# Eight more first-layer tiles inside the gate matrix's building, gathered rows dealt 1.75 to a tile

## The chip, the core and the metric

One core of a Trainium2 chip runs the whole kernel. The metric is the device time of one execution in microseconds (us), and a kernel is judged by the median of several executions.

## The reference

A decoder layer on 512 tokens of 1024 numbers, all in float32: RWKV-7 time mixing and dilated attention side by side, then a PEER feed-forward layer with product keys. The change lies in the last one. For each token the query of each of 8 heads picks 16 of 16384 experts; an expert is one row of `u_tab` and one of `v_tab`:

```python
def eval_block(args):
    xc, ec, gc = args
    u = u_tab[ec]
    act = jax.nn.gelu(jnp.einsum('cd,chkd->chk', xc, u), approximate=False)
    return jnp.einsum('chk,chkd->cd', act * gc, v_tab[ec])
...
h = h + peer_ffn(rms_norm(h, norm_ffn[layer]), ...)
return rms_norm(h, norm_final)
```

## The kernel before, in words

Three of the four blocks of 128 tokens (384 tokens) get their experts densely: all 16384 experts are computed in 128 **tiles** of 128 experts, and a gate matrix of 384 tokens by 16384 experts, which is zero where an expert was not picked, multiplies the hidden values. The fourth block of tokens gets its 8 x 16 = 128 picks by gathers: for each pick one block of 128 rows of `u` and one of 128 rows of `v`, each 128 x 1024.

*A tile's first layer* (`hidden` in the tensor block, L2328) is 24 matmuls of 384 columns: 8 pieces of the inner dimension, three passes each (`three_pass`, L192 to L194), since both sides are split in a high and a low part. ScalarE makes the high part `u_hi` (L2110), VectorE the low part `u_lo` (L2219), two buffers each; SP loads the raw tile `wq_raw` (L2028, four buffers), where the load of a tile waits for the `u_lo` of the tile four before. ScalarE applies the gelu. *The second layer* (`outputs`, L2352) is 18 matmuls of 512 columns that add into six banks of PSUM; it needs `v_hi` (ScalarE, L2191), `v_lo` (VectorE, L2283), the gated hidden values (L2279) and their parts `a_hi` (L2193) and `a_lo` (L2286).

The first layers of 34 tiles are computed in the routing stage, and their hidden values stored in `hidden_ahead`. `experts` (L1921), the function that the change is in, has three stretches:

1. *The building* of the gate matrix, 48 steps of 8 tokens. A step (`place`, L2338) is 8 matmuls of a one-hot matrix of rows with one of gated columns. VectorE makes the columns and the rows of even steps (`one_hot`, L2227 and L2230), ScalarE the rows of odd ones (`mark_rows`, L2116 and L2119); ScalarE takes the result to `gate_stage` (L2130), and POOL stores it every 8 steps (L2084). Behind each odd step PE does the first layer of one further tile; its hidden values go to `hidden_ahead` too (`run_ahead` L2138, `store` L2142). These are tiles 1 to 24, and tile 0 lies ahead of the first step.
2. Tiles 25 to 29 in the same way, with no steps. So `NMID` = 30 tiles are computed ahead here, and `NAHEAD` = 34 + 30 = 64 in all.
3. *The last stage*, 128 tiles: the first `NLATE` = 64 with both layers, then the 64 whose hidden values SP reads back (`load_hidden`, L2042; this is the tail). Beside them run the gathers. They are dealt to the tiles by `steps_before(n)`: step i is the dot product of gathered block i of `u` (L2237) and, if i >= 24, the addition of gathered block i-24 of `v` to `h` (`combine`, L2250). The steps number 128 + 24 = 152.

The orders are written out by hand, one program for each engine, and semaphores couple them. VectorE's order within a tile of the last stage: `u_lo`, the tile's dot products, gating, `v_lo`, `a_lo`, the tile's combinations. POOL issues in turn the gather of `u` block i, which waits for dot product i-3, and of `v` block i-24, which waits for combination i-27 (three buffers each). PE's order: first layer of tile n, second layer of tile n-1. At the end ScalarE squares the rows of the gathered block behind the last combination (`act.wait_ge(s_sum, NSEL)`, L2197), and the final norm follows (L2296 to L2312).

```python
def steps_before(n):
    if n <= NLATE:
        return n * 5 // 3
    return min(NLATE * 5 // 3 + (n - NLATE) * 3 // 4, NSEL + LAG)
```

Of the kernel before, what the change touches and what calls it, by code (L numbers as in the profile page):

```python
# [57 lines left out]
NSW = TD // SW  # L58
NSEL = PH * TOPK
NEARLY = 34  # L60
NMID = 30
NAHEAD = NEARLY + NMID
NLATE = NKEY - NAHEAD

# [1856 lines left out]
def experts(nc, S, dram):  # L1921
# [3 lines left out]
    UR, SB = RQ, len(ROUTE_TILES)  # L1925
# [4 lines left out]
    LAG = TOPK + 8  # L1930
    BATCH = TOPK
    Q = 8
    R = 3
    NSTEP = TD // Q
    PER = SW // Q
    with ExitStack() as ctx:
        def sb(name, shape, dt=F32):
# [50 lines left out]
        tab = S.tab  # L1988
        NH = NMID + NLATE

# [7 lines left out]
        def steps_before(n):  # L1998

            if n <= NLATE:  # L2000
                return n * 5 // 3
            return min(NLATE * 5 // 3 + (n - NLATE) * 3 // 4, NSEL + LAG)

        def low_done(m):


            return s_ulo, m - 1

        def by_act(r):
            return r % 2 == 1  # L2010

        def route_stored(eng):

# [8 lines left out]
        @block.sync  # L2022
        def _(sp):
            def load_u(m):
                if m >= UR and m < NH:
                    if m - UR >= 2:
                        sp.wait_ge(*low_done(m - UR))
                    sp.dma_start(u_raw[:, (SB + m) % UR, :], dram["u_t"][:, NEARLY + m, :]).then_inc(  # L2028
                        s_u[(SB + m) % UR], 16)

            def load_v(n):
                if n >= VR:
                    sp.wait_ge(s_vlo, n - VR + 1)
                sp.dma_start(v_raw[:, n % VR, :], dram["v"][:, tile_of(n), :]).then_inc(s_v[n % VR], 16)

            def load_gates(g):
                if g >= GR:
                    sp.wait_ge(s_gated, GN * (g - GR + 1))
                j = tile_of(GN * g)
                sp.dma_start(gates[:, g % GR, :, :, :], dram["gates_in"][:, :, j:j + GN, :]).then_inc(s_g[g % GR], 16)  # L2040

            def load_hidden(n):  # L2042
                m = n - NLATE
                if m >= HR:
                    sp.wait_ge(s_gated, n - HR + 1)
                sp.dma_start(ahead[:, m % HR, :], dram["hidden"][m]).then_inc(s_back[m % HR], 16)

            for r in range(NSTEP):
                if r % 2 == 1:
                    load_u(r // 2 + UR)  # L2050
            sp.wait_ge(s_used, NSTEP)
            for m in range(NSTEP // 2 + UR, NMID + UR):
                load_u(m)
                if m == NMID:
                    for n in range(VR - 1):
                        load_v(n)
            for e in range(2):
                written(sp, e)
            load_gates(0)
            route_stored(sp)  # L2060
            for k in range(HR):
                sp.wait_ge(s_store[k], 16 * len(range(k, NMID, HR)))
            for n in range(NKEY):
                if n % GN == 0 and n + GN < NKEY and n < NLATE - 2:
                    load_gates(n // GN + 1)
                load_u(NMID + UR + n)
                if NLATE <= n + 2 < NKEY:
                    load_hidden(n + 2)
                if n + VR - 1 < NKEY:
                    load_v(n + VR - 1)  # L2070
                if n % GN == 0 and n + GN < NKEY and n >= NLATE - 2:
                    load_gates(n // GN + 1)
            for i, t in enumerate((GT, *range(GT))):
                for d in range(2):
                    w = slice(d * T, (d + 1) * T)
                    sp.wait_ge(s_sc, 2 * i + d + 1)
                    sp.dma_start(dram["out"][t * P:(t + 1) * P, w], S.h[:, t, w]).then_inc(s_out, 16)
            sp.wait_ge(s_out, 32 * TT)

        @block.gpsimd  # L2080
        def _(pool):
            for s in range(NSW):
                pool.wait_ge(s_taken, PER * (s + 1))
                pool.dma_start(dram["gates"][s], stage[s % 2][:, :, :]).then_inc(s_written[s % 2], 16)  # L2084
            pool.wait_ge(s_used, NSTEP)
            written(pool, 0)
# [18 lines left out]
        def _(act):  # L2105
# [56 lines left out]
            store(0)  # L2162
            for r in range(NSTEP):
                take_gates(r)
                if by_act(r + 2) and r + 2 < NSTEP:
                    mark_rows(r + 2)
                if r % 2 == 1:
                    m = r // 2 + 1
                    run_ahead(m)
                    split_u(m + 2)  # L2170
                    store(m)
            for m in range(NSTEP // 2 + 1, NMID):
                run_ahead(m)
                split_u(m + 2)
                store(m)
# [36 lines left out]
        def _(dve):  # L2212
            v = nc.vector

            def split_u(m):
                if m < NH:
                    dve.wait_ge(s_uhi, m - 1)
                    dve.wait_ge(s_h, m - 1)
                    v.tensor_tensor(u_lo[:, m % 2, :], u_raw[:, (SB + m) % UR, :], u_hi[:, m % 2, :].bitcast(F32),  # L2219
                                    ALU.subtract).then_inc(s_ulo, 1)  # L2220
# [32 lines left out]
            v.tensor_scalar(minus_row[:, 0:TD], tab[:, 0, 0:TD], -1.0, None, ALU.mult).then_inc(s_minus, 1)  # L2253
            for r in range(NSTEP):
                one_hot(r)
                if r % 2 == 0 and r >= 2:
                    split_u(r // 2 + 1)
            for m in range(NSTEP // 2 + 1, NMID + 1):
                split_u(m)
            written(dve, 0)  # L2260
            for n in range(NKEY):
# [7 lines left out]
                if n < NLATE:  # L2269
                    dve.wait_ge(s_gelu, NMID + n + 1)  # L2270
                    hidden = act_g[:, p, :]
                else:
                    m = n - NLATE
                    dve.wait_ge(s_alo, n - 1)
                    dve.wait_ge(s_back[m % HR], 16 * (m // HR + 1))
                    hidden = ahead[:, m % HR, :]
# [49 lines left out]
        @block.tensor  # L2326
        def _(pe):
            def hidden(m):  # L2328
                if m >= 2:
                    pe.wait_ge(*low_done(m))  # L2330
                    pe.wait_ge(s_gelu, m - 1)
                for k in range(KT):
                    w = slice(k * P, (k + 1) * P)
                    last = three_pass(nc, S.ps[:, m % 2, 0:TD], u_hi[:, m % 2, w], u_lo[:, m % 2, w],
                                      S.xn_hi[:, k, 0:TD], S.xn_lo[:, k, 0:TD], k == 0, k == KT - 1)
                last.then_inc(s_h, 1)

            def place(r):  # L2338
                if by_act(r):
                    pe.wait_ge(s_rows_act, r // 2 + 1)  # L2340
                else:
                    pe.wait_ge(s_rows, r // 2 + 1)
                if r >= R:
                    pe.wait_ge(s_taken, r - R + 1)
                for q in range(Q):
                    pe.wait_ge(s_cols, Q * r + q + 1)
                    b, at = divmod(q * P, T)
                    last = nc.tensor.matmul(S.ps[:, 2 + 2 * (r % R) + b, at:at + P], rows[r % R][:, q, :],  # L2348
                                            cols[r % R][:, q, :], start=True, stop=True)
                last.then_inc(s_used, 1)  # L2350

            def outputs(n, tokens=range(GT)):  # L2352
                if tokens[0] == 0:
                    pe.wait_ge(s_vlo, n + 1)
                    pe.wait_ge(s_alo, n + 1)
                if n == 0:
                    pe.wait_ge(s_taken, NSTEP)
                p = n % 2
                for t in tokens:
                    x = slice(t * P, (t + 1) * P)  # L2360
                    for d in range(2):
                        w = slice(d * T, (d + 1) * T)
                        last = three_pass(nc, S.ps[:, out_bank(t, d), :], a_hi[:, p, x], a_lo[:, p, x],
                                          v_hi[:, p, w], v_lo[:, p, w], n == 0, n == NKEY - 1)
                        if n == NKEY - 1:
                            last.then_inc(s_last, 1)
                if n < NKEY - 1 and tokens[-1] == GT - 1:
                    last.then_inc(s_o, 1)

            hidden(0)  # L2370
            for r in range(NSTEP):
                place(r)
                if r % 2 == 1:
                    hidden(r // 2 + 1)
            for m in range(NSTEP // 2 + 1, NMID):
                hidden(m)
            for n in range(NKEY):
                if n < NLATE:
                    hidden(NMID + n)
                if 0 < n < NKEY - 1:  # L2380
                    outputs(n - 1)
            outputs(NKEY - 2, range(0, GT - 1))
            outputs(NKEY - 1, range(0, 1))
            outputs(NKEY - 2, range(GT - 1, GT))
            outputs(NKEY - 1, range(1, GT))
# [154 lines left out]
```

## Time and profile before

| | |
|---|---|
| median of 3 runs | 1646.18 us (1642.42 to 1646.26) |
| the profiled execution | 1644.21 us, span of the core 1642.1 us |
| PE busy | 1613.8 us, 98% |
| weight loads busy | 1433.1 us, 87% |
| VectorE (DVE) busy | 1288.7 us, 78% |
| ScalarE (ACT) busy | 701.9 us, 43% |
| GpSimd (POOL) busy | 597.9 us, 36% |
| DMA | 384.51 MB, mean 234 GB/s |

The busy times are of one profiled execution. PE is matmuls and PEld their weight loads, which overlap; matmuls overlap each other as well, so the pace of matmuls is read from starts and not from durations. Line numbers are those of the kernel before; in the changed kernel the same lines stand up to six further down.

### The profile page before, as it was taken

Reading aid. Unit: us, or ns where it says so; the run is one execution under the profiler, and the core shown is the slowest. Engines: PE = TensorE matmul, PEld = TensorE weight load, DVE = VectorE, ACT = ScalarE, POOL = GpSimd, SP = SyncE. Lnnn points to the kernel's source line nnn. Section 1 sums busy time; section 2 is a strip of 40 time slices with the busy share of each in tenths; the row PEclk is TensorE's granted clock in tenths of the full one; section 3 lists DMA queues with packets and bytes.
Section 4 is the critical chain, followed back from the end, with each engine's and each line's share of the span. In section 5 each row is a group of like instructions: output and inputs, shape, how many; then the busy total and the mean of one; then the engine's idle time right before and its main releaser. Section 6 shows DMA issues by size and latency. Waiting matters only on the chain.

```text
span 1642.1 us, 28184 instructions
## 1 busy us (share of the span) xinstructions
PE 1613.8 (98%) x10843; PEld 1433.1 (87%) x10843; DVE 1288.7 (78%) x2665; ACT 701.9 (43%) x1175; POOL 597.9 (36%) x400
## 2 busy tenths in 40 slices
PE   9999999999999999999999999999999999999997
PEld 7877589888889999999989999999899998888886
DVE  5647676884999987888546678888898899997777
ACT  5234542343333347888733333333333333333334
POOL 3100054203557761000012255666466565442110
PEclk9999999999999999999999999999999999999999
DMA  7332010133343453765697799999999999999994
GB/s 264 103 99 56 1 54 4 40 131 98 101 139 126 140 175 116 276 222 196 241 374 260 281 316 372 331 357 370 352 361 339 372 360 369 413 410 352 326 316 154
DMA packets 130724, 384.51 MB, mean 234 GB/s; under 512 B 12704, under 2 KB 53920, under 8 KB 129568
## 3 DMA queue, kind: packets, MB, share of 16 engines
q1 hardware_dynamic: 83216, 210.18, 36.4%
q0 software_dynamic: 37728, 159.40, 25.8%
q10 hardware_dynamic: 9648, 13.14, 2.2%
q8 instruction: 86, 1.41, 0.4%
q14 instruction: 46, 0.38, 0.1%
HBM read 340.73 MB, written 39.85 MB: 232 GB/s over the span
## 4 chain that ended last, share of the span: by engine, by line
PE 44%; DMA 8%; POOL 4%; DVE 3%; issue 2%; ACT 1%; SPq 0%; DVEq 0%; ACTq 0%
PE ps L192 13%; PE ps L193 13%; PE ps L194 13%; DMA u_selected<-in_u_rows,expert_index 6%; PE ps L2348 5%; POOL v_selected L2100 2%; POOL u_selected L2091 1%; DMA wq_raw<-in_u_t 1%; DVE h L2250 1%; DVE v_lo L2283 0%; DVE a_lo L2286 0%; DVE u_lo L2219 0%; DVE hidden L2279 0%; DVE h L2305 0%; DVE dot_products L2237 0%
## 5 line engine op out<-in xcount | busy, mean ns | idle before, releaser
L192 PE MATMUL ps<-v_hi,a_hi 128*128 128x512 f32 x768 | 299.3, 390 | 2.6 <-DVE a_lo L2286 2.2
L193 PE MATMUL ps<-v_lo,a_hi 128*128 128x512 f32 x768 | 298.8, 389 | 0.0
L194 PE MATMUL ps<-v_hi,a_lo 128*128 128x512 f32 x768 | 298.7, 389 | 0.0
L2100 POOL DMA_INDIRECT v_selected<-in_v,expert_index x128 | 186.6, 1458 | 272.4 <-DVE h L2250 255.1
L192 PE MATMUL ps<-xn_hi,u_hi 128*128 128x384 f32 (+1 forms) x768 | 260.3, 339 | 5.2 <-DVE u_lo L2219 2.4
L194 PE MATMUL ps<-xn_hi,u_lo 128*128 128x384 f32 (+1 forms) x768 | 257.8, 336 | 0.0
L193 PE MATMUL ps<-xn_lo,u_hi 128*128 128x384 f32 (+1 forms) x768 | 257.7, 336 | 0.0
L2091 POOL DMA_INDIRECT u_selected<-in_u_rows,expert_index x128 | 179.7, 1404 | 153.4 <-DVE hidden_selected L2237 124.1
L2283 DVE TENSOR_TENSOR v_lo<-wout_raw,v_hi 128x1024 fp32r<-128x1024 f32 x128 | 156.6, 1223 | 70.5 <-ACT v_hi L2191 69.9
L2191 ACT ACTIVATE v_hi<-wout_raw 128x1024 fp32r<-128x1024 f32 x128 | 135.3, 1057 | 154.4 <-PE ps L194 154.4
L2237 DVE CUSTOM_DVE_ANT_0 dot_products<-u_selected,xn_tok 128x1024 bf16<-128x1024 f32 x128 | 154.4, 1222 | 38.0 <-DMA u_selected<-in_u_rows,expert_index 37.8
L192 PEld LDWEIGHTS ps<-v_hi,a_hi 128*128 128x128 f32 x768 | 144.1, 188 | 31.9 <-DVE v_lo L2283 3.9
L1698 POOL TENSOR_TENSOR wq_lo<-wq_raw,wq_hi 128x1024 fp32r<-128x1024 f32 x48 | 121.2, 2528 | 138.9 <-ACT wq_hi L1746 138.9
L194 PEld LDWEIGHTS ps<-v_hi,a_lo 128*128 128x128 f32 x768 | 144.1, 188 | 29.8
L193 PEld LDWEIGHTS ps<-v_lo,a_hi 128*128 128x128 f32 x768 | 144.1, 188 | 27.6
L2250 DVE SCALAR_TENSOR_TENSOR h<-v_selected,act_selected,h 128x1024 f32<-128x1024 f32 x128 | 164.1, 1282 | 5.0 <-DMA v_selected<-in_v,expert_index 1.9
L2219 DVE TENSOR_TENSOR u_lo<-wq_raw,u_hi 128x1024 fp32r<-128x1024 f32 x92 | 112.4, 1222 | 54.6 <-ACT u_hi L2110 54.6
L192 PEld LDWEIGHTS ps<-xn_hi,u_hi 128*128 128x128 f32 x768 | 144.2, 188 | 9.2 <-issue 3.7
L2184 ACT ACTIVATE hidden<-ps 128x384 f32<-128x384 f32 x64 | 31.4, 491 | 270.9 <-PE ps L194 270.9
L193 PEld LDWEIGHTS ps<-xn_lo,u_hi 128*128 128x128 f32 x768 | 144.3, 188 | 2.6
L194 PEld LDWEIGHTS ps<-xn_hi,u_lo 128*128 128x128 f32 x768 | 144.2, 188 | 0.3
L192 PE MATMUL ps<-xn_hi,wq_hi 128*128 128x384 f32 (+1 forms) x384 | 137.0, 357 | 0.0
(333 smaller groups left out, 3032.4 us busy)
## 6 DMA issues: line engine op xcount, KB each, us to landing
wq_raw<-in_u_t SPq DMA_DIRECT2D x128, 512.0 KB, 4.9
wout_raw<-in_v SPq DMA_DIRECT2D x128, 512.0 KB, 7.2
gate_matrix<-gate_stage POOLq DMA_DIRECT2D x6, 4096.0 KB, 13.3
gates<-gate_matrix SPq DMA_DIRECT2D x32, 768.0 KB, 9.0
win_raw<-in_win_t SPq DMA_DIRECT2D x25, 512.0 KB, 3.9
mixed<-hidden_ahead SPq DMA_DIRECT2D x64, 192.0 KB, 7.7
wq_raw<-in_wq_t SPq DMA_DIRECT2D x16, 512.0 KB, 3.6
hidden_ahead<-hidden_route ACTq DMA_DIRECT2D x34, 192.0 KB, 2.0
```

Of the source, the lines that this page charges most:

```text
L192: nc.tensor.matmul(out, w_hi, m_hi, start=first, stop=False)
L193: nc.tensor.matmul(out, w_hi, m_lo, start=False, stop=False)
L194: return nc.tensor.matmul(out, w_lo, m_hi, start=False, stop=last)
L1698: st.do(pool.tensor_tensor(w_lo[:, n % SPL, :], raw[:, n % RQ, :], w_hi[:, n % SPL, :].bitcast(F32), ALU.subtract), s_lo)
L2091: pool.indirect_dma_start(u_sel[:, i % GB, :], None, u_rows, bass.IndirectOffsetOnAxis(S.expert[:, i:i + 1], 0)).then_inc(s_usel[i % GB], 16)
L2100: pool.indirect_dma_start(v_sel[:, k % GB, :], None, v_rows, bass.IndirectOffsetOnAxis(S.expert[:, k:k + 1], 0)).then_inc(s_vsel[k % GB], 16)
L2191: act.activation(v_hi[:, n % 2, :], v_raw[:, n % VR, :], ACT.Copy).then_inc(s_vhi, 1)
L2219: v.tensor_tensor(u_lo[:, m % 2, :], u_raw[:, (SB + m) % UR, :], u_hi[:, m % 2, :].bitcast(F32), ALU.subtract).then_inc(s_ulo, 1)
L2237: v.tensor_tensor_reduce(products[:, i % 2, :], u_sel[:, i % GB, :], S.xn_tok[:, :], 1.0, 0.0, ALU.mult, ALU.add, h_sel[:, i:i + 1]).then_ ...
L2250: v.scalar_tensor_tensor(S.h[:, GT, :], v_sel[:, k % GB, :], a_sel[:, k:k + 1], S.h[:, GT, :], ALU.mult, ALU.add).then_inc(s_sum, 1)
L2283: v.tensor_tensor(v_lo[:, p, :], v_raw[:, n % VR, :], v_hi[:, p, :].bitcast(F32), ALU.subtract).then_inc(s_vlo, 1)
L2348: last = nc.tensor.matmul(S.ps[:, 2 + 2 * (r % R) + b, at:at + P], rows[r % R][:, q, :], cols[r % R][:, q, :], start=True, stop=True)
```

## The change

`NMID` grows from 30 to 38, so `NAHEAD` from 64 to 72, and `NLATE` shrinks from 64 to 56. In the building a first-layer tile no longer follows every odd step, but the steps r with r % 8 in (1, 2, 4, 5, 7): five in eight steps, 30 in all, and tiles 31 to 37 follow the last step. On VectorE the `u_lo` of such a tile now stands behind the one-hot rows of its own step, where it stood one step earlier. The tiles of the last stage with both layers get 7/4 steps of the gathers each where they had 5/3, the others 3/4 as before.

```diff
-NMID = 30
+NMID = 38
...
+    WITH_TILE = [r for r in range(NSTEP) if r % 8 in (1, 2, 4, 5, 7)]
+    NWITH = len(WITH_TILE)
...
             if n <= NLATE:
-                return n * 5 // 3
-            return min(NLATE * 5 // 3 + (n - NLATE) * 3 // 4, NSEL + LAG)
+                return n * 7 // 4
+            return min(NLATE * 7 // 4 + (n - NLATE) * 3 // 4, NSEL + LAG)
...
+        def tile_after(r):
+
+            return WITH_TILE.index(r) + 1 if r in WITH_TILE else 0
...
-            for r in range(NSTEP):
-                if r % 2 == 1:
-                    load_u(r // 2 + UR)
+            for m in range(UR, NWITH + UR):
+                load_u(m)
             sp.wait_ge(s_used, NSTEP)
-            for m in range(NSTEP // 2 + UR, NMID + UR):
+            for m in range(NWITH + UR, NMID + UR):
                 load_u(m)
...
-                if r % 2 == 1:
-                    m = r // 2 + 1
+                m = tile_after(r)
+                if m:
                     run_ahead(m)
                     split_u(m + 2)
                     store(m)
-            for m in range(NSTEP // 2 + 1, NMID):
+            for m in range(NWITH + 1, NMID):
...
                 one_hot(r)
-                if r % 2 == 0 and r >= 2:
-                    split_u(r // 2 + 1)
-            for m in range(NSTEP // 2 + 1, NMID + 1):
+                if tile_after(r) >= 2:
+                    split_u(tile_after(r))
+            for m in range(NWITH + 1, NMID + 1):
                 split_u(m)
...
                 place(r)
-                if r % 2 == 1:
-                    hidden(r // 2 + 1)
-            for m in range(NSTEP // 2 + 1, NMID):
+                if tile_after(r):
+                    hidden(tile_after(r))
+            for m in range(NWITH + 1, NMID):
                 hidden(m)
```

ScalarE in the building, before: two steps' results are taken (L2130), the rows of a step marked (L2116, L2119), and one tile finished (gelu L2138, `u_hi` L2110, store L2142), and so on.

```order
L2130 ACTIVATE gate_stage<-ps 128x128x8 x2
L2116 ACTIVATE wout_raw<-consts_late,mixed 128x128 x8
L2119 ACTIVATE wout_raw<-wout_raw 128x1024
L2138 ACTIVATE mixed<-ps 128x384
L2110 ACTIVATE u_hi<-wq_raw 128x1024
L2142 DMA hidden_ahead<-mixed 128x384
```

The same place of the change, where the lines are five further down:

```order
L2135 ACTIVATE gate_stage<-ps 128x128x8
L2143 ACTIVATE mixed<-ps 128x384
L2115 ACTIVATE u_hi<-wq_raw 128x1024
L2147 DMA hidden_ahead<-mixed 128x384
L2135 ACTIVATE gate_stage<-ps 128x128x8
L2121 ACTIVATE wout_raw<-consts_late,mixed 128x128 x8
L2124 ACTIVATE wout_raw<-wout_raw 128x1024
L2135 ACTIVATE gate_stage<-ps 128x128x8
L2143 ACTIVATE mixed<-ps 128x384
L2115 ACTIVATE u_hi<-wq_raw 128x1024
L2147 DMA hidden_ahead<-mixed 128x384
```

Here a tile stands behind an even step alone, and the next one two steps later.

VectorE at the end of the last stage, before: the last three tiles with their gating (L2279), `v_lo` (L2283) and `a_lo` (L2286), the last combination (L2250), and the first operation of the final norm (L2296).

```order
L2250 SCALAR_TENSOR_TENSOR h<-v_selected,act_selected,h 128x1024
L2279 TENSOR_TENSOR hidden<-mixed,gates 128x384
L2283 TENSOR_TENSOR v_lo<-wout_raw,v_hi 128x1024
L2286 TENSOR_TENSOR a_lo<-hidden,a_hi 128x384
L2279 TENSOR_TENSOR hidden<-mixed,gates 128x384
L2283 TENSOR_TENSOR v_lo<-wout_raw,v_hi 128x1024
L2286 TENSOR_TENSOR a_lo<-hidden,a_hi 128x384
L2296 SCALAR_TENSOR_TENSOR o_ss<-o_ss 128x1
```

The same place of the change:

```order
L2284 TENSOR_TENSOR hidden<-mixed,gates 128x384
L2288 TENSOR_TENSOR v_lo<-wout_raw,v_hi 128x1024
L2291 TENSOR_TENSOR a_lo<-hidden,a_hi 128x384
L2255 SCALAR_TENSOR_TENSOR h<-v_selected,act_selected,h 128x1024
L2284 TENSOR_TENSOR hidden<-mixed,gates 128x384
L2288 TENSOR_TENSOR v_lo<-wout_raw,v_hi 128x1024
L2291 TENSOR_TENSOR a_lo<-hidden,a_hi 128x384
L2255 SCALAR_TENSOR_TENSOR h<-v_selected,act_selected,h 128x1024
L2301 SCALAR_TENSOR_TENSOR o_ss<-o_ss 128x1
```

Each of the last two tiles has a combination behind it now, the very last `a_lo` too.

## Rows read from the trace of the kernel before

**Rows 1.** Windows: the building's period, the gathers' dense stretch, the tail.
```profile
core 0: us, PE busy (x) PEld busy (x) DVE busy (x) ACT busy (x) POOL busy (x), PEclk, DMA share, GB/s
660.90:691.80 30.90, 30.90 (x227) 30.90 (x226) 25.83 (x73) 27.05 (x53) 0.58 (x1) 1.00 0.62 230
...
1050.00:1250.00 200.00, 198.51 (x1007) 181.01 (x1006) 171.58 (x215) 69.18 (x97) 124.93 (x80) 1.00 0.95 355
1370.00:1490.00 120.00, 120.00 (x531) 99.34 (x531) 113.56 (x156) 45.27 (x60) 54.16 (x40) 1.00 1.04 411
```

**Rows 2.** Waits of the weight loads, 810 us to the end: total, times, longest.
```profile
PEld ps L192 <- DVE v_lo L2283: 3.9, 4, 1.8
PEld ps L192 <- DVE u_lo L2219: 2.7, 1, 2.7
```

**Rows 3.** Waits of VectorE, from 850 to 950 and from 1050 to 1250 us.
```profile
DVE hidden L2279 <- ACT hidden L2184: 15.9, 10, 2.4
...
DVE dot_products L2237 <- DMA u_selected<-in_u_rows,expert_index: 21.0, 10, 4.1
DVE v_lo L2283 <- ACT v_hi L2191: 1.3, 3, 0.7
```

**Rows 4.** Groups of VectorE from 1054.6 to 1245.3 us.
```profile
L2237 DVE CUSTOM_DVE_ANT_0 dot_products<-u_selected,xn_tok 128x1024 bf16<-128x1024 f32 x38 | 46.0, 1224 | 21.0 <-DMA u_selected<-in_u_rows,expert_index 21.0
```

**Rows 5.** Order in time of VectorE and ScalarE, start of the last stage.
```profile
847.18 0.55 DVE L2286 TENSOR_TENSOR a_lo<-hidden,a_hi 128x384 fp32r<-128x384 f32 x1
...
876.52 0.55 DVE L2286 TENSOR_TENSOR a_lo<-hidden,a_hi 128x384 fp32r<-128x384 f32 x1
...
884.78 0.55 DVE L2286 TENSOR_TENSOR a_lo<-hidden,a_hi 128x384 fp32r<-128x384 f32 x1
...
881.22 0.49 ACT L2184 ACTIVATE hidden<-ps 128x384 f32<-128x384 f32 x1 [5.47 <-PE ps L194]
```

**Rows 6.** All waits, from 1050 to 1370 us: the one of the weight loads.
```profile
PEld ps L192 <- DVE v_lo L2283: 2.4, 2, 1.8
```

**Rows 7.** Chain that ended last, building: start, duration of two steps.
```profile
629.98 3.57 PE ps L2348 x32
637.71 3.57 PE ps L2348 x32
```

**Rows 8.** Order in time of VectorE, the last tiles.
```profile
1614.62 0.55 DVE L2286 TENSOR_TENSOR a_lo<-hidden,a_hi 128x384 fp32r<-128x384 f32 x1
...
1618.70 0.55 DVE L2286 TENSOR_TENSOR a_lo<-hidden,a_hi 128x384 fp32r<-128x384 f32 x1
1619.17 1.28 DVE L2250 SCALAR_TENSOR_TENSOR h<-v_selected,act_selected,h 128x1024 f32<-128x1024 f32 x1
```

**Rows 9.** Groups of instructions, the building's period from 660.9 to 691.8 us.
```profile
L2219 DVE TENSOR_TENSOR u_lo<-wq_raw,u_hi 128x1024 fp32r<-128x1024 f32 x4 | 4.9, 1226 | 5.1 <-ACT u_hi L2110 5.1
L2110 ACT ACTIVATE u_hi<-wq_raw 128x1024 fp32r<-128x1024 f32 x4 | 4.2, 1048 | 0.0
```

**Rows 10.** DMA issues of the page: count, size, median us to landing.
```profile
wq_raw<-in_u_t SPq DMA_DIRECT2D x128, 512.0 KB, 4.9
...
gate_matrix<-gate_stage POOLq DMA_DIRECT2D x6, 4096.0 KB, 13.3
gates<-gate_matrix SPq DMA_DIRECT2D x32, 768.0 KB, 9.0
...
hidden_ahead<-mixed ACTq DMA_DIRECT2D x30, 192.0 KB, 3.6
```

**Rows 11.** Chain that ended last, behind the building.
```profile
822.77 17.73 DMA wq_raw<-in_u_t
```

**Rows 12.** Landings of the `u` gathers: 1050 to 1250 us, then 1370 to 1490.
```profile
DMA to landing us min/median/max: 6.0/8.7/12.5
...
DMA to landing us min/median/max: 6.7/7.8/9.1
```

**Rows 13.** Chain that ended last, the end.
```profile
1626.10 1.22 ACT u_selected L2151 x4
...
1628.88 1.42 DVE h L2305 x2
```

## Prediction

> **What bounds the kernel now.** I read the windows first, then the waits, then the order in time of the engines that wait. In the stretch of the gate matrix's building, and in two stretches of the last stage, the reader is to see PE busy for nearly the whole of each window and a clock of 1.00 [rows 1]. So this kernel is bound by TensorE almost everywhere, and moving TensorE's work about can gain only where it idles. Its idle time after 810 us is small: its weight loads wait 3.9 us for `v_lo` and 2.7 us for `u_lo` [rows 2].
>
> Behind PE comes a second limit. In the last stage each tile brings 5/3 steps of a gathered `u` row block (a dot product) and a gathered `v` row block (added to `h`). Early in the stage VectorE waits for ScalarE's gelu, which waits for PE: 15.9 us in 100. From 1050 to 1250 us that is gone: it waits 21.0 us for gathers to land and only 1.3 us behind ScalarE [rows 3]. There VectorE is not held by PE; it runs as fast as the gathers let it. Its steps: from 1054.6 to 1245.3 us, where a dot product begins right behind either end, there are 38 [rows 4], so 190.7 / 38 = 5.02 us a step. PE would want 5/3 steps in a tile of 8.27 us (`a_lo` at 876.52 and 884.78 [rows 5]), which is 4.96. The gathers are just at their limit already, and PE lost 2.4 us there and shortly after [rows 6].
>
> **The moved tiles.** In the building, two gate steps take 3.57 us and the next pair begins 7.73 us after the last [rows 7]; a first-layer tile between them takes PE 7.73 - 3.57 = 4.16 us. In the last stage a tile with its first layer takes 8.27 us, and one without takes 4.08 (`a_lo` at 1614.62 and 1618.70 [rows 8]), so there a first layer takes 4.19. Eight of them move: 8 x (4.16 - 4.19) = -0.2 us, which I count as **nothing**. Six lie beside gate steps and two behind the last; the arithmetic is the same.
>
> This needs the building to stay PE's. In one period of eight steps (30.9 us) ScalarE is busy 27.05 us and VectorE 25.83 [rows 1]. The period grows by 4.16 to 35.1 us; ScalarE gets one more gelu and one more `u_hi` (0.49 and 1.05 us), VectorE one more `u_lo` (1.23) [rows 5, 9]: 28.6 and 27.1 of 35.1 us, less tight than before. The waits in order: `u_lo` of a tile now stands right behind the one-hot rows of its own step, but its `u_hi` hangs on the tile two earlier, and there are always another tile and at least three gate steps between, 4.16 + 3 x 1.79 = 9.5 us, while ScalarE's whole work for two steps and a tile is now 27.05 / 4 = 6.8 us. It fits. On SP's queue eight more loads of `u` (512 KB) go ahead of its wait for the last gate step, each behind the `u_lo` of four tiles before; ScalarE's queue gets eight more stores of 192 KB, and SP reads them back in the last stage. The building moves 4096 + 5 x 704 KB in 35.1 us, 222 GB/s against 230 now. POOL's gate stores come every 35.1 us instead of 30.9 and land in 13.3 [rows 10]. All that costs nothing.
>
> **The start of the last stage.** Now the load of `u` issued at 822.77 lands 17.73 us later [rows 11], in a pile of the last gate store, three gathers and three `v` loads, and PE waits 2.7 us. With seven tiles instead of five behind the building, the same load is issued some 8 us later after the gate store, whose 13.3 us are then over, and so are the gathers. I take the **2.7 us as gained** (bounds: 0 and 2.7).
>
> **The gathers, 1.75 to a tile.** PE still wants a tile in 8.27 us, so a step every 4.73 us, where 5.02 was the best that they did. The bytes of a tile: `u` 512, `v` 512, gates 768 / 4 and 5/3 x 1024 KB of gathers, a gathered block being as large as a tile of `u` [rows 10], 2.99 MB; at the pace of 5.02 a step a tile takes 8.37 us, 357 GB/s, and the window has 355 [rows 1]. With 1.75 steps it is 3.08 MB; at 355 GB/s a tile takes **8.67 us**. From the steps alone it is 1.75 x 5.02 = 8.79. The lower bound is 8.27, where the gathers are no limit. I take 8.67, since the fixed work of a tile on VectorE (three subtractions and the gating) is now spread over more steps: 0.40 us lost a tile.
>
> How many tiles: the first `v` steps come with step 24, tile 14. Before, VectorE lost its waits on ScalarE at about 1050 us; the stage's first `a_lo` was at 847.18 [rows 5], so that was tile 24. With 5% more demand I put it at **tile 20**, and 56 - 20 = 36 tiles lose 14.4 us (32 to 42 tiles: 12.8 to 16.8). VectorE has a lead to give up first: a tile's first layer ends at 881.22, its `a_lo` at 884.78 + 0.55 = 885.3, and PE asks for that 4.08 + 4.16 later, at 889.5 [rows 5]: 4.1 us. So **+10.3 us**, and the waits of now go into it: **-2.4 us**. What is late next is `v_lo` and `a_lo`, in front of the second-layer product; behind VectorE's wait for a gather stand its gating and both subtractions.
>
> The order also gets tighter. POOL issues `u` of step j only behind `v` of step j-25, and that one waits for the combination of step j-28, four steps back. In the pattern 1, 2, 2 one dot product in five is the second of its tile and hangs on the last combination two tiles back; in 1, 2, 2, 2 it is two in seven.
>
> The rule that speaks most against the change is in the Trainium skill (HBM Reference, Specifications (TRN2)): about 358 GB/s effective per core. The row of the tail, 411 GB/s, disagrees with it for this kernel, which runs on one core [rows 1]; the same section allows about 425 to a core that streams alone. By 358 the tile would take an estimated 8.60 us.
>
> **The tail**, tiles without a first layer, has 72 instead of 64 with the same 0.75 steps each. Dot products run through 40 of them instead of 30, so the stretch of 411 GB/s lasts some 163 us instead of 120. In that stretch there is no wait for a gather in VectorE's list, landings are 6.7 / 7.8 / 9.1 us, and PE is whole [rows 1, 12]. 0 us.
>
> **The end.** 98 + 54 = 152 steps end exactly in tile 127; now the last combination is at 1619.17, two tiles before the end [rows 8]. In the changed order one stands behind the very last `a_lo` (two tiles of 4.08 us behind the one at 1618.70, over at 1627.3). ScalarE's squares of the gathered token tile wait for it; they start at 1626.10 now, and would at 1627.3 + 1.2 + 0.1 = 1628.6. Everything behind, root, scaling (1628.88), adding, is one chain without a wait for PE [rows 13]: **+2.6 us** (bounds 0 and 2.6).
>
> **The sum.** The profiled execution took 1644.21 us for a span of 1642.1: 1644.2 - 2.7 - 2.4 + 10.3 + 2.6 = **1652.0 us**. The median of the runs shown, 1646.18, is 2.0 above that execution and their lowest 1.8 below it, so I leave the figure there. A difference under 0.3% (4.9 us) can't be told from none.
>
> **The rivals.**
> (a) *The gathers keep up.* Landings fall to those of the tail, 7.8 us against 8.7 from 1050 to 1250 [rows 12], the demand at PE's pace being 372 GB/s and the tail having carried 411. For it: PE lost only 2.4 us. Against: 38 steps in a row without a hold by PE were slower than 4.73. The point that decides is a step of 4.73 us. It gives 1644.2 - 2.7 - 2.4 + 2.6 = 1641.7 us, the same.
> A lone gather of 512 KB is an estimated 2.0 + 1.2 = 3.2 us by the Trainium skill's fit (DMA: Bandwidth & Descriptors, Anatomy of one DMA), which would make this rival certain; the rows with 6.0 / 8.7 / 12.5 us under load disagree.
> (b) *As (a), and the last combination is early enough*, its cost being hidden by something that I missed: 1639.1, faster. The chain at the end speaks against.
> (c) *A pile-up.* Every microsecond by which landings grow comes back about once in two tiles, since a chain of four steps holds one landing: at 1 us more, 0.5 us a tile, so 0.90 x 36 - 4.1 = 28.3 and 1670.0 us. Against: the bandwidth of the window is no higher than before.
> (d) *The building starves*: `u_lo` behind the one-hot rows of its step comes late 0.5 to 1 us in each of 30 tiles, 1657 to 1672 us with the rest as in (a). The change doesn't keep PE full then, which is what moving tiles there presumes. The busy shares speak against.
>
> **The numbers.** Forecast 0.42, of it 0.09 with so little loss that it is within 0.3%; (a) 0.36; (b) 0.08; (c) 0.11; (d) 0.03. Slower: 0.33 + 0.11 + 0.03 = 0.47; same 0.45; faster 0.08. Both signs are near, so the range goes from 1640 to 1664; it leaves out most of (c) and the lower half of (b). The forecast's own range is 1645 to 1660.
>
> **What would show it.** Right: two gate steps and a tile still 7.73 us in the building; no wait for `u_lo` of 2.7 us at the stage's start; between tiles 20 and 56 `a_lo` every 8.6 to 8.8 us, PE idle behind `a_lo` and `v_lo` by some 10 us, waits for `u_selected` over 35 us; 4.08 us in the tail; squares at the end 1.3 us behind the last `a_lo`. Wrong: `a_lo` at 8.27 throughout, or PE idle in the building.

## The result, and the profile after

The change makes the kernel slower: 1661.57 us median of 4 runs against 1644.82 of the kernel before, ratio 1.0108 (95% interval 1.0092 to 1.0124). The profiled execution has a span of 1658.4 us against 1642.1, 16.3 more; it is the one compared below.

The windows of the changed kernel: one period of the building, the dense stretch of the last stage, the tail (columns as in [rows 1]).

```profile
670.00:705.10 35.10, 35.10 (x250) 35.10 (x249) 27.10 (x74) 28.51 (x55) 0.57 (x1) 1.00 0.60 223
...
1080.00:1280.00 200.00, 194.12 (x973) 175.87 (x972) 171.76 (x216) 67.45 (x96) 128.04 (x81) 0.99 0.96 356
1370.00:1490.00 120.00, 119.39 (x525) 97.57 (x524) 112.87 (x155) 45.52 (x59) 58.28 (x44) 1.00 1.04 410
```

The building is as full as before, with VectorE 27.1 and ScalarE 28.5 us busy of 35.1. In the dense stretch PE has lost 5.9 us of 200, where it had lost 1.5 [rows 1]. A stretch of eight gate steps with its five tiles takes 35.09 us everywhere in the building; with four tiles it took 30.93, so a moved tile costs 4.16 us there.

The waits of the weight loads from 850 us to the end, and the waits of VectorE from 1080 to 1280 us:

```profile
PEld ps L192 <- DVE v_lo L2288: 16.5, 9, 3.5
PEld ps L192 <- issue: 2.2, 7, 0.5
PEld ps L192 <- DVE u_lo L2224: 1.3, 1, 1.3
```

```profile
DVE dot_products L2242 <- DMA u_selected<-in_u_rows,expert_index: 26.5, 14, 3.7
```

PE waits 16.5 us for `v_lo`, where it was 3.9 [rows 2]. And VectorE has one kind of wait left in the dense stretch: it is never held by PE any more, only by the `u` gathers.

The pace of the dense stretch, from the order in time of VectorE: `a_lo` of tile 16 and the dot product in front of the gating of tile 55, the last tile with a first layer:

```profile
1005.87 0.55 DVE L2291 TENSOR_TENSOR a_lo<-hidden,a_hi 128x384 fp32r<-128x384 f32 x1
...
1341.34 1.22 DVE L2242 CUSTOM_DVE_ANT_0 dot_products<-u_selected,xn_tok 128x1024 bf16<-128x1024 f32 x1 [3.26 <-DMA u_selected<-in_u_rows,expert_index]
1342.49 0.08 DVE L2242 DVE_READ_ACCUMULATOR2_ANT hidden_selected<- 128x1 f32 x1
1342.49 0.55 DVE L2284 TENSOR_TENSOR hidden<-hidden,gates 128x384 f32<-128x384 f32 x1
1342.96 1.22 DVE L2288 TENSOR_TENSOR v_lo<-wout_raw,v_hi 128x1024 fp32r<-128x1024 f32 x1
1344.09 0.55 DVE L2291 TENSOR_TENSOR a_lo<-hidden,a_hi 128x384 fp32r<-128x384 f32 x1
```

`a_lo` of tile 55 begins at 1344.09, so 39 tiles took 338.2 us, 8.67 us each; PE's own pace is 8.27. The groups of VectorE between a dot product at 1012.1 and the one at 1341.3 count the steps:

```profile
L2242 DVE CUSTOM_DVE_ANT_0 dot_products<-u_selected,xn_tok 128x1024 bf16<-128x1024 f32 x67 | 81.4, 1221 | 42.4 <-DMA u_selected<-in_u_rows,expert_index 42.3
```

67 steps in 329.2 us are 4.91 us a step (8.67 / 1.75 gives 4.95), where PE wanted 4.73.

The end, from the chain that ended last: the last `a_lo`, the last combination, the squares, the scaling [rows 13].

```profile
1640.53 0.55 DVE a_lo L2291
1641.08 1.21 DVE h L2255
...
1642.31 1.34 ACT u_selected L2156 x4
...
1645.20 1.41 DVE h L2310 x2
```

From here on I give PE's idle time as the sum of what the distance of two matmuls' starts has above its usual value (0.227 us in the second layer, 0.173 in the first). "End" is the time from the start of the last matmul to the end of the span. The dense stretch is the tiles with both layers, and it ends where the second layer of the last of them starts. The figures are good to a few tenths of a us.

| us | before | after | change |
|---|---|---|---|
| idle at the stage's start (the 40 us up to its first second layer) | 3.5 | 1.6 | -1.9 |
| idle in the dense stretch | 2.7 | 15.9 | +13.2 |
| idle in the tail | 0.1 | 1.5 | +1.4 |
| end | 9.2 | 11.9 | +2.7 |
| the rest of the span | | | +0.9 |

Of the rest, 1.7 us are a cost of the longest wait. PE waits 3.2 us for tile 55, and behind the wait the granted clock is the lower of its two levels (1.2 GHz): 0.50. Seven of the next matmuls start about 0.43 us apart instead of 0.227. The same follows the wait of 2.5 us that ends at 1208.6. Windows of the change, the second wait and what follows each of the two:

```profile
1208.70:1212.10 3.40, 3.40 (x8) 2.69 (x9) 3.30 (x3) 1.02 (x2) 1.93 (x1) 0.50 1.00 325
1341.60:1344.70 3.10, 0.12 (x1) 0.00 (x0) 3.10 (x6) 1.58 (x3) 0.00 (x0) 1.00 1.02 407
1345.20:1348.60 3.40, 3.40 (x10) 2.61 (x9) 3.30 (x4) 0.53 (x1) 2.18 (x2) 0.50 0.91 279
```

In the kernel before, the clock is 1.00 from 848 to 1636 us. The 1.6 us lost at 1208.7 are inside the 15.9, since VectorE set the pace there. Against the 1.7 us, the building begins 1.3 us earlier in the change (its first gate step at 628.5 instead of 629.8 us), behind stages that no edit touches. What is left is some 0.5 us.

### The profile page after: what moved, and what is told of

It is laid out like the page before. It is cut to its first block, busy times and chain, and to the rows that moved or that the text cites. A ratio compares the mean times of both kernels' runs of the same rounds, so it can differ in the third digit from the quotient of the medians.

```text
span 1658.4 us, 28200 instructions
## 1 busy us (share of the span) xinstructions
PE 1617.3 (98%) x10843; PEld 1435.8 (87%) x10843; DVE 1288.0 (78%) x2665; ACT 703.8 (42%) x1175; POOL 599.3 (36%) x400
## 4 chain that ended last, share of the span: by engine, by line
PE 33%; DMA 14%; DVE 7%; POOL 4%; issue 3%; ACT 0%; DVEq 0%; ACTq 0%
DMA u_selected<-in_u_rows,expert_index 10%; PE ps L192 9%; PE ps L194 9%; PE ps L193 9%; PE ps L2353 5%; DMA mixed<-hidden_ahead 4%; POOL v_selected L2105 3%; DVE h L2255 2%; POOL u_selected L2096 1%; DVE v_lo L2288 1%; DVE a_lo L2291 1%; DVE hidden L2284 1%; DMA hidden_ahead<-mixed 1%; DVE dot_products L2242 1%; DVE u_lo L2224 0%
## 5 line engine op out<-in xcount | busy, mean ns | idle before, releaser
L192 PEld LDWEIGHTS ps<-v_hi,a_hi 128*128 128x128 f32 x768 | 144.9, 189 | 46.8 <-DVE v_lo L2288 16.5
L194 PE MATMUL ps<-xn_hi,wq_lo 128*128 128x384 f32 (+1 forms) x384 | 136.2, 355 | 0.0
## 6 DMA issues: line engine op xcount, KB each, us to landing
gate_matrix<-gate_stage POOLq DMA_DIRECT2D x6, 4096.0 KB, 15.6
```

The costliest lines, as they stand in the source:

```text
L192: nc.tensor.matmul(out, w_hi, m_hi, start=first, stop=False)
L194: return nc.tensor.matmul(out, w_lo, m_hi, start=False, stop=last)
```

## The experiments

Three theories. **R**, the ring: each gather has three buffers, and POOL issues a `u` gather only behind a `v` gather that waits for the combination four steps back; four steps can't be done faster than one landing plus the work between, and that gives some 4.9 to 5.0 us a step. **W**, the width: the DMA carries no more than about 355 GB/s of this mix, so a tile's bytes set 8.67 us. **M**: the cost lies in the moved tiles. R and W both gave 8.67 us ahead of the result, so the agreement of that number shows neither.

The chain that ended last, from 1175 to 1198 us, shows one turn of R's ring in the change: a landing of `u`, the tile's gating, `v_lo` and `a_lo`, the combination of step 64, then POOL's issues of `v` of step 67, `u` of 68, `v` of 68 and `u` of 69.

```profile
1175.57 10.49 DMA u_selected<-in_u_rows,expert_index
...
1187.32 0.47 DVE hidden L2284
1187.79 0.63 DVE v_lo L2288
1188.42 0.42 issue
1188.85 0.55 DVE a_lo L2291
1189.40 1.21 DVE h L2255
...
1190.86 1.94 POOL v_selected L2105
...
1193.10 1.97 POOL u_selected L2096
...
1195.38 1.32 POOL v_selected L2105
...
1197.00 8.16 DMA u_selected<-in_u_rows,expert_index
```

Dot product 65 starts at 1186.09 and dot product 69 at 1205.19: four steps in 19.1 us, with one landing of 8.2 us among them.

### One part at a time

*The dealing alone*: the kernel before with

```diff
             if n <= NLATE:
-                return n * 5 // 3
-            return min(NLATE * 5 // 3 + (n - NLATE) * 3 // 4, NSEL + LAG)
+                return n * 7 // 4
+            return min(NLATE * 7 // 4 + (n - NLATE) * 3 // 4, NSEL + LAG)
```

> The kernel before with nothing changed but the dealing: 7/4 steps to each of its 64 tiles with both layers, 3/4 after. Theory R (the gathers' ring of three buffers holds a step to 4.95 to 5.0 us) and theory W (the DMA carries no more than 355 GB/s of this mix) both say 8.67 us a tile from about tile 16 to the end of the 112 + a few steps at 7/4, that is 48 tiles x 0.40 = 19 us, less the 2.7 us that the kernel before already loses there: 1644.8 + 16 = 1661 us, with nothing at the end since the last combination comes early. Theory M (the cost lies in the moved tiles, the denser building or the longer tail) says no change, 1645 us.

Measured: 1662.76 us, ratio 1.0124 (1.0107 to 1.0141). From tile 16 to 63 a tile takes 8.68 us, and the dense stretch has some 20 us of idle. It is 19.9 us above the kernel before, more than the whole loss of the change; M falls.

*The moved tiles alone*: the change with `n * 5 // 3`, and in the tail `(n - NLATE) * 5 // 6`.

> The change with 5/3 steps to a tile as before, and 5/6 in the tail to place the rest. R and W: the stage's first 56 tiles lose no more than before, some 2.5 us; start gains 1.5, so 1644.8 - 1.5 = 1643 us plus what the tail loses: VectorE would be busy 3.2 - 1.1 + 0.83 x 2.3 = 4.0 of 4.08 us a tile and the DMA would have to carry 1.79 MB in 4.08 us, 438 GB/s; at 411 GB/s a tile takes 4.36 us, over some 42 tiles up to 12 us: between 1645 and 1655. Theory M: 1661 as the change.

Measured: 1651.58 us, ratio 1.0054 (1.0037 to 1.0071). Dense stretch 1.4 us idle at 8.28 us a tile, start 0.3, end 9.2: the moved tiles cost nothing where they lie and gain 3 us at the start. But the tail takes 14.5 us more than 4.08 us a tile (the last tile left out; 1.7 of them at the lower clock behind a wait of 3.4 us): the steps have nowhere to go. In it VectorE waits, in a list from 1330 to 1500 us, for something that isn't an engine:

```profile
DVE hidden L2284 <- issue: 12.4, 3, 5.1
DVE v_lo L2288 <- ACT v_hi L2196: 2.4, 3, 0.8
```

It is the hidden values that SP reads back. The chain has such a load in front of the longest wait, and from 1330 to 1480 us these loads take up to 15.4 us to land:

```profile
1351.69 13.22 DMA mixed<-hidden_ahead
```

```profile
DMA to landing us min/median/max: 5.2/8.6/15.4
```

### Ring or width

*Four buffers for each gather* in the change; the fourth ones lie in `S.mixed`, which is free once the building is over.

```diff
-    GB = 3
+    GB = 4
...
-        u_sel = sb("u_selected", [P, GB, D])
+        u_in = sb("u_selected", [P, 3, D])
+        spare = S.mixed[:, 3:7, :].rearrange("p a t -> p (a t)")
+        u_sel = [u_in[:, 0, :], u_in[:, 1, :], u_in[:, 2, :], spare[:, 0:D]]
```

(and `v_sel` in the same way.)

> The change with four buffers for each of the two gathers, the fourth ones in memory that is free after the building. R: the chain now closes over five steps instead of four, so a step could come every 4 us, PE holds the tile at 8.27 and the 13 us of waits in the first 56 tiles go: 1661.6 - 13 - up to 1.5 = 1647 to 1649 us, with 372 GB/s in that stretch. W: the bandwidth stays at 355 to 358 GB/s, the tile at 8.6 to 8.7 and the time at 1659 to 1662.

Measured: 1647.08 us, ratio 1.0020 (1.0007 to 1.0033), 14.5 us less than the change. The same window as above, and in it the waits of VectorE and the landings of the `u` gathers:

```profile
1080.00:1280.00 200.00, 200.00 (x1018) 183.15 (x1017) 181.35 (x227) 68.51 (x99) 131.30 (x84) 1.00 0.99 374
```

```profile
DVE v_lo L2291 <- ACT v_hi L2199: 16.7, 13, 1.3
```

```profile
DMA to landing us min/median/max: 5.7/9.9/12.2
```

PE is whole, the wait for gathers is gone, and VectorE is held by PE again. The DMA moves 374 GB/s, above W's limit. And a gather takes *longer* to land, 9.9 us against 7.5 in the same window of the change:

```profile
DMA to landing us min/median/max: 5.4/7.5/11.0
```

A landing isn't slow or fast by itself; what counted was how many steps may be under way during it. W falls for the dense stretch, and R stands. (The experiment with fewer bytes, below, shows what R leaves open.)

*The order on POOL*: three buffers, but each `v` gather issued one step later, so that it no longer stands ahead of the next `u`.

```diff
-            for i in range(NSEL + LAG):
+            for i in range(NSEL + LAG + 1):
...
-                k = i - LAG
+                k = i - LAG - 1
```

> The change with POOL issuing each v gather one step later, behind the next u gather, so a u gather no longer stands behind a wait for the combination four steps back but behind that of five. R as I hold it (the pace is set by u standing behind v): waits for u shrink, waits for v appear, since a v block is now issued only 1 step before its use; a v landing of 6 to 9 us against some 5 us a step and the work between: about as much is lost there, 1655 to 1668 us. W: 1661 whatever the order.

Measured: 1648.01 us, ratio 1.0028 (1.0015 to 1.0040). I had expected as much to be lost at `v` as was won at `u`, and was wrong: the dense stretch idles some 5 us instead of 15.9 (2.2 of them one tile behind its end). W, which had 1661 whatever the order, falls here too. The waits of VectorE from 1080 to 1280 us:

```profile
DVE h L2255 <- DMA v_selected<-in_v,expert_index: 20.6, 15, 3.4
DVE v_lo L2288 <- ACT v_hi L2196: 2.8, 4, 0.8
```

The waits did move to `v`, and are nearly as long, 20.6 against 26.5 us. But the combination stands at the end of a tile's work on VectorE, behind `a_lo`, and PE wants nothing from it; the dot product stands in front of `v_lo` and `a_lo`. So I read it that the same wait is cheap behind the product that PE needs, and dear ahead of it; the edit also lets a `u` gather hang on the combination five steps back instead of four, and the two effects weren't tried apart. One step of order recovers most of the loss, with no byte of memory.

*Fewer bytes*: of each `v` tile of the second layer only columns 0 to 127 of 1024 are loaded; the second layer reads old values in the rest, so this part of the sum isn't computed.

> The change, but of each v tile of the second layer only 128 of 1024 columns are loaded (the others keep what stood in the buffer): 448 KB a tile less, 2.62 MB. W: at 8.27 us a tile that is 317 GB/s, far below 355, no wait: 1648 us. R: the ring's pace hangs on how long a gather takes to land; if landings fall from 8 to 9 us to 6 or less the waits go too, 1648; if they stay at 7 or more, since gathers crowd each other, a part stays: 1650 to 1655.

Measured, one run: 1642.32 us, 319 GB/s in the window, 1.3 us idle in the dense stretch. The loss goes, as W says and as R says for short landings. But the landings of the `u` gathers did not get short:

```profile
DMA to landing us min/median/max: 5.3/8.4/11.6
```

For a median of 7 or more I had expected 1650 to 1655, so this branch of R was wrong: VectorE's wait for `u` fell from 26.5 to 11.7 us in the window, while the median landing rose from 7.5 to 8.4. The ring is held by the landings that stand in its chain, and the median of all isn't a measure of these. Bytes count as well as order, then; by which step of the chain they act stays open.

### Where the steps lie

*The steps dealt early*: the change with 3 steps to each of the first 8 tiles, then 74 in 48.

```diff
-            if n <= NLATE:
-                return n * 7 // 4
-            return min(NLATE * 7 // 4 + (n - NLATE) * 3 // 4, NSEL + LAG)
+            if n <= 8:
+                return 3 * n
+            if n <= NLATE:
+                return 24 + (n - 8) * 37 // 24
+            return min(98 + (n - NLATE) * 3 // 4, NSEL + LAG)
```

> The change with the steps dealt otherwise: 3 to each of the first 8 tiles, where no v block is gathered yet (VectorE 6.7 of 8.27 us), then 74 in 48 tiles, 1.54 to a tile. R: 8.27 / 1.54 = 5.37 us a step is wanted and 5.0 possible, so no wait in the dense stretch: 1661.6 - 13 = 1648 us. W: 2.86 MB a tile, 346 GB/s, also no wait: 1648. If the first 8 tiles are too dense for three buffers (a gather must land within 8.27 us and does in 5 to 6), a few us more. Theory M: 1661.

Measured: 1653.26 us, ratio 1.0067 (1.0050 to 1.0084). From tile 16 on a tile takes 8.24 us as expected, but three waits in the first tiles (4.9, 1.0 and 1.9 us, at 885, 916 and 926 us) make 7.8 of the stretch's 9.7 us of idle, and 1.6 more are the lower clock behind the first of them. 3 steps a tile were too dense for three buffers; the "few us more" of the expectation decided it.

*The last tiles eased*: four steps fewer in all (`LAG = TOPK + 4`), taken from tiles 50 to 55.

```diff
+            if n <= 50:
+                return n * 7 // 4
             if n <= NLATE:
-                return n * 7 // 4
-            return min(NLATE * 7 // 4 + (n - NLATE) * 3 // 4, NSEL + LAG)
+                return 87 + (n - 50) * 7 // 6
+            return min(94 + (n - NLATE) * 3 // 4, NSEL + LAG)
```

> The change with four steps less in all (LAG = 20, 148 steps), taken from the last tiles with both layers: 7/4 steps to a tile up to tile 49, then 7 steps in tiles 50 to 55; the tail and the last tile's combination as in the change, so the +2.6 us at the end stay. Theory L (VectorE's lead of 4.1 us is taken back where the first layers end, since PE then asks for a_lo one first layer, 4.16 us, sooner): VectorE catches up in the last six tiles and the wait of 3.2 us at the change of stretches goes as well: idle in the dense stretch (50 - 16) x 0.40 - 4.1 = 9.5 us instead of 15.9, 1655 us. Rival N (the lead plays no part, only the number of dense tiles): 15.9 x 34 / 39 = 13.9 us idle, 1659.5 us, with a wait of some 3 us still at tile 55.

Measured: 1655.18 us, ratio 1.0070 (1.0050 to 1.0089); dense stretch 10.7 us idle. Theory L had said 1655 and 9.5, rival N 1659.5 and 13.9. In the change the weight loads' wait from 1336 to 1350 us is

```profile
PEld ps L192 <- DVE v_lo L2288: 3.5, 1, 3.5
```

and in this kernel there is no wait for VectorE at all from 1280 to 1400 us, only

```profile
PEld ps L192 <- issue: 0.5, 2, 0.2
```

So the wait at the change of stretches is gone, as L says and N doesn't, and the idle is nearer to L's. With the wait goes the lower clock behind it, 1.7 us that neither theory counted. The kernel with the dealing alone has the same wait at the end of its own dense stretch, tile 63, from 1370 to 1390 us:

```profile
PEld ps L192 <- DVE v_lo L2283: 3.1, 1, 3.1
```

*The end*: the change with `LAG = TOPK + 6`, 150 steps.

> The change with the v steps 22 instead of 24 behind the u steps (LAG = 22), so 150 steps, the last in tile 125. The +2.6 us at the end go if they come from the last combination behind the last a_lo: 1661.6 - 2.6 = 1659.0 us, squares again right behind the last a_hi. If the end is held by something else: 1661.6. The dense stretch keeps its waits either way; it may gain or lose 1 us by two steps less of lead.

Measured: 1658.10 us, ratio 1.0087 (1.0063 to 1.0111), 3.5 less than the change; end 9.2 us instead of 11.9, dense stretch 17.6. The 2.7 us are the last combination's. The start and the tail gain 2 us as well, and the dense stretch gives most of it back.

### Versions that use it

*The kernel before with four buffers.*

> The kernel before with four buffers for each gather. R: its 2.7 us of waits in the dense stretch go, 1644.8 - 2.7 = 1642 us. W: the same 1644.8, since the bytes in a tile are what they were. M says nothing here.

Measured: 1643.94 us, ratio 0.9996 (0.9985 to 1.0007), no difference. The dense stretch's 2.7 us of idle did go, to 0.0, but the start idles 5.6 us instead of 3.5: PE waits 4.0 us in one piece instead of 2.6, and the window behind that wait (844.6 to 848.0 us) has a clock of 0.51, where before it had 1.00. The longer wait comes by what the fourth gather adds to the pile of transfers there, I suppose, which wasn't tried apart.

*The change with four buffers and LAG = 22.*

> The change with four buffers for each gather and LAG = 22. Both effects were seen alone (four buffers 1647.1, LAG = 22 some 2.7 us at the end); if they add: 1647.1 - 2.7 = 1644.4 us, about what the kernel before takes. If they share something, 1646 to 1647.

Measured: 1643.57 us, ratio 0.9992 (0.9983 to 1.0002). The two add, and the change so mended is level with the kernel before.

*Four buffers, LAG = 20, 13/7 steps to a tile and 2/3 in the tail.*

> A try at a version better than both: the change with four buffers, LAG = 20, and the steps dealt 13/7 to a tile with both layers and 2/3 in the tail, so that the tail's pressure falls too. Ring: 4.45 us a step wanted, some 4 possible with five steps in the chain. VectorE 3.2 + 13/7 x 2.3 = 7.5 of 8.27 us. DMA 3.19 MB a tile, 386 GB/s, which is above the 374 seen with four buffers and below the 411 of the tail. If it holds: idle at the start 0.3 instead of 3.5, dense stretch 0.1 instead of 2.7, tail 0 to 1, the end as before: 1643.5 - 3.1 - 2.6 = 1637.8 to 1639 us, 0.3% faster than before. If the DMA cannot carry 386 GB/s of this mix, 0.2 us or more a tile come back: 1645 to 1650.

Measured: 1641.91 us, ratio 0.9986 (0.9977 to 0.9995): the fastest, by 0.14%, and clear of 1 by its interval. Its windows, dense stretch and start of the tail:

```profile
1080.00:1280.00 200.00, 200.00 (x1017) 183.06 (x1017) 188.55 (x238) 69.85 (x100) 144.08 (x91) 1.00 1.01 389
1340.00:1440.00 100.00, 97.69 (x425) 80.52 (x424) 87.10 (x119) 35.82 (x48) 38.57 (x32) 0.98 1.03 398
```

The DMA carries 389 GB/s of the mix that W held to 355, and PE is whole. What keeps it from the 1638 of the expectation is the tail, 4.1 us above 4.08 us a tile: 2.5 in one wait at 1345 us, for hidden values that took 13.2 us to land, and 1.5 behind it at a clock of 0.51.

## Why the prediction was right or wrong

The direction was right and the time was inside the range (1640 to 1664), but the forecast of 1652.0 was 9.6 us low: of 17 us of loss it had 6 to 8. The step that failed is the lead of VectorE, subtracted from a loss that takes it back.

- **The moved tiles cost nothing**: right. The building's shares came out as worked out (27.1 and 28.5 us of 35.1, 223 GB/s), rival (d) didn't come, and the experiment with the dealing alone loses more without any moved tile.
- **The start, -2.7 us**: right within a microsecond. 1.9 less in the profiled execution, 3.1 in eight of the nine experiments with this start. In the ninth and in the profiled change, a store of hidden values takes the place of the late `u` load; the chain has it:

```profile
839.76 14.24 DMA hidden_ahead<-mixed
...
854.47 1.06 ACT u_hi L2115
855.55 1.24 DVE u_lo L2224
856.84 0.45 PE ps L192
```

- **8.67 us a tile**: right, 8.67 measured. But the reason that I chose it for, 355 GB/s, was false: with four buffers the DMA gives 374 and then 389. What stands is the other argument, that VectorE was held by nothing but gathers for 38 steps, so that the ring had little left to give. Its 5.02 us a step wasn't the ring's best, though: 4.91 to 4.95 was measured, and 8.79 us a tile by the steps alone would have been too much. That 8.67 fits so closely is in part luck.
- **Tile 20**: too late. By tile 16 VectorE had already lost its wait on PE; 39 tiles instead of 36 make 1.2 us.
- **"VectorE has a lead to give up first": this is the step that failed**, 4.1 us. The lead is real as long as PE does a first layer between two second layers. At tile 55 it doesn't, asks for `a_lo` 4.16 us sooner, and finds 3.2 us of idle in one piece: the loan is called in. So the dense stretch loses 39 x 0.40 = 15.6 us, and 15.9 were measured. The experiment that eases the last six tiles shows it, and the kernel with the dealing alone has the same wait at its tile 63. Before the change VectorE had caught up by its tile 63, so the profile of before has no such wait to show; that the lead disappears stood in the order of PE.
- **No term for the clock**: 1.7 us. The prediction read a clock of 1.00 in its windows and priced a wait at its own length. Behind the wait of 3.2 us PE also ran at 0.50 until 1348.6 us.
- **The waits of now, -2.4**: right, 2.7.
- **The tail, 0 us**: 1.4 us. The stretch was called whole since no wait was in the list; but it had 1.04 of the DMA's share, and five experiments took 4.0 to 14.5 us more than 4.08 us a tile there, the most where it was given 5/6 steps a tile. Why that was 6.3 us with four buffers and 1.8 in the change with three I haven't settled.
- **The end, +2.6 us**: right, 2.7.

So 36 x 0.40 - 4.1 = 10.3 should have been 15.6, and the tail 1.4; with these the sum is 1658.7 by the profiled execution of before, 1.9 below the one of after (1660.58), and the 1.7 of the clock make nearly all of that.

Rival (a), the gathers keep up, had 0.36, and its evidence was that the tail carried 411 GB/s. That was a fact about the DMA, and it was true; the limit lay in the order of waits, at the landings that this load of bytes gave.

## What to carry to other kernels

When an engine is held by landings alone, first count the steps that may be under way and follow the chain of one buffer back to itself, before adding up bytes: one more buffer, or one step of order on the issuing queue, was worth 14 of 17 us here. Fewer bytes did it too, so try all three. Place a wait behind what the bounding engine needs, not ahead of it. And a lead of one engine over another holds only while the pattern holds: look at each change of pattern for what it takes back, and don't subtract the lead from a loss that lasts until there. Look at the clock behind a wait of the bounding engine too, for a long wait can cost more than its length.

## What the runs showed that I had not expected

- A 512 KB gather landed in 7.5 us (median) with three buffers and in 9.9 with four, and the kernel with the slower landings was 14.5 us faster.
- VectorE waited 20.6 us for `v` gathers in 200 us and PE lost nothing in that window.
- Four buffers in the kernel before moved 2.7 us of idle out of the dense stretch and put 2.1 in at the start.
- Behind two of the three longest waits of PE in the dense stretch of the change (2.5 and 3.2 us) the granted clock was 0.50, and the matmuls that followed took 1.6 and 1.7 us more. Behind the third, 3.0 us at 1309.5, it stayed at 1.00; why, no run shows.
